# B values and six pairs' B probabilities turned by VectorE and scratch arrays instead of TensorE

**Trace summary.** One profiled execution on the slowest core, in us unless ns is written; L12 is line 12 of the kernel. 1 busy time (PEld: TensorE's weight loads), 2 busy tenths in 40 slices (PEclk: granted clock), 3 DMA queues, 4 the chain that ended last, 5 costly groups with the idle time before them and its releaser, 6 DMA issues.

```text
span 2826.8 us, 45485 instructions
## 1 busy us (share of the span) xinstructions
PE 2811.7 (99%) x13348; PEld 2355.5 (83%) x13348; DVE 1763.2 (62%) x2946; ACT 1301.3 (46%) x2695; POOL 1274.1 (45%) x926
## 2 busy tenths in 40 slices
PE   9999999999999999999999999999999999999998
PEld 7888888888888888888888888888888888888886
DVE  5555679623777777862267666895137766678625
ACT  5444456523444445652244444664235444456521
POOL 5444444444444434444444444444444444344441
PEclk9999999999999999999999999999999999999999
DMA  6444322355555532235565653324464444332442
GB/s 211 132 133 131 95 82 82 111 175 177 169 168 167 163 91 86 86 94 179 172 191 172 174 172 94 86 82 131 156 214 131 131 155 151 89 86 82 137 157 101
DMA packets 298996, 381.26 MB, mean 135 GB/s; under 512 B 120544, under 2 KB 136960, under 8 KB 295168
## 3 DMA queue, kind: packets, MB, share of 16 engines
q1 hardware_dynamic: 295088, 364.04, 43.5%
q10 hardware_dynamic: 3792, 15.73, 1.4%
HBM read 325.14 MB, written 57.70 MB: 135 GB/s over the span
## 4 chain that ended last, share of the span: by engine, by line
PE 98%; DVE 1%; issue 1%; DMA 1%; SPq 0%; POOL 0%; ACTq 0%; ACT 0%; POOLq 0%; DVEq 0%
PE acc L601 68%; PE sc L601 18%; PE pv L601 9%; PE sc L649 2%; PE sc L686 1%; DMA first_x<-in_x_t 0%; DMA values_scratch<-tmp 0%; DMA raw<-in_wall 0%; PE sc L624 0%; ACTq L1073 0%; POOL wl L1317 0%; DVE last_sums L1814 0%; DVE last_sums L1813 0%; SPq L465 0%; DVE s L1564 0%
## 5 line engine op out<-in xcount | busy, mean ns | idle before, releaser
L1317 POOL TENSOR_TENSOR wl<-raw,wh 128x512 fp32r<-128x512 f32 x920 | 1273.4, 1388 | 1509.1 <-ACT wh L943 1503.7
L943 ACT ACTIVATE wh<-raw 128x512 fp32r<-128x512 f32 x920 | 575.7, 630 | 1055.6 <-PE acc L601 728.7
L601 PE MATMUL acc<-xh,wh 128*128 128x512 f32 x2624 | 1034.0, 394 | 1.3 <-DVE xl L1350 1.3
L601 PE MATMUL acc<-xh,wl 128*128 128x512 f32 x2624 | 1022.7, 390 | 0.0
L601 PE MATMUL acc<-xl,wh 128*128 128x512 f32 x2624 | 1022.7, 390 | 0.0
L601 PEld LDWEIGHTS acc<-xh,wl 128*128 128x128 f32 x2624 | 492.6, 188 | 105.3
L601 PEld LDWEIGHTS acc<-xh,wh 128*128 128x128 f32 x2624 | 493.2, 188 | 98.4 <-DVE xl L1350 2.2
L601 PEld LDWEIGHTS acc<-xl,wh 128*128 128x128 f32 x2624 | 493.6, 188 | 94.3
L1350 DVE TENSOR_TENSOR xl<-prob,xh 128x512 f32 x48 | 55.6, 1158 | 236.1 <-ACT xh L943 236.1
L601 PE MATMUL sc<-wh,mixh 128*128 128x512 f32 x496 | 193.5, 390 | 0.1
L601 PE MATMUL sc<-wl,mixh 128*128 128x512 f32 x496 | 193.0, 389 | 0.0
(11 more groups left out here) (220 smaller groups left out, 3591.6 us busy)
## 6 DMA issues: line engine op xcount, KB each, us to landing
raw<-in_wall SPq DMA_DIRECT2D x920, 256.0 KB, 2.7
res_scratch<-res ACTq DMA_DIRECT2D x12, 1024.0 KB, 4.1
res<-res_scratch SPq DMA_DIRECT2D x12, 1024.0 KB, 4.9
res<-in_x SPq DMA_DIRECT2D x8, 1024.0 KB, 7.1
x_scratch<-res SPq DMA_DIRECT2D x8, 1024.0 KB, 5.1
x_t_scratch<-turned SPq DMA_DIRECT2D x128, 64.0 KB, 2.5
prob<-x_t_scratch SPq DMA_DIRECT2D x32, 256.0 KB, 2.8
res<-x_scratch SPq DMA_DIRECT2D x8, 1024.0 KB, 6.1
```

The lines of the kernel that those rows point to most:

```text
L601: return nc.tensor.matmul(o, lhsT, rhs, start=start, stop=stop)
L943: return nc.scalar.activation(o, i, ACT.Copy, scale=scale)
L1317: nc.gpsimd.tensor_tensor(wl[:, s, :], raw[:, s, :], wh[:, s, :].bitcast(F32), ALU.subtract).then_inc(w_lo, 1)
```

**Timings so far.**

| | before |
|---|---|
| time, median of 3 runs | 2829.93 us |
| profiled execution, its own time | 2828.63 us |
| its span | 2826.8 us |
| PE busy | 2811.7 us (99% of the span) |
| DVE busy | 1763.2 us (62%) |
| ACT busy | 1301.3 us (46%) |
| POOL busy | 1274.1 us (45%) |
| DMA, mean over the span | 135 GB/s |

**Reference program.**

```python
h = jnp.einsum('bsd,de->bse', x, w_in)
a_v, a_gate, b_q, b_k, b_v, b_gate, c_q, c_k, c_v, c_gate = jnp.split(h, _split_points(), axis=-1)
a_out = pool_mixer(a_v, a_group_w, a_scale) * jax.nn.silu(a_gate)
b_out = swa_sink_attention(b_q, b_k, b_v, b_sinks) * jax.nn.silu(b_gate)
c_out = chunk_relbias_attention(c_q, c_k, c_v, c_rel_bias) * jax.nn.silu(c_gate)
mix = jnp.concatenate([a_out, b_out, c_out], axis=-1)
y = jnp.einsum('bse,ed->bsd', mix, w_out)
return _layer_norm(DEEPNORM_ALPHA * x + y, ln_gain, ln_bias)
...
# swa_sink_attention, after rotary q and k; kb, vb: own chunk and the one before
s = jnp.einsum('bnqhgd,bnkhd->bnhgqk', qc, kb).astype(jnp.float32) * (B_HEAD_DIM ** -0.5)
...
p = jax.nn.softmax(jnp.concatenate([s, sink], axis=-1), axis=-1)[..., :-1]
o = jnp.einsum('bnhgqk,bnkhd->bnqhgd', p.astype(vb.dtype), vb)
```

**Patch.** TensorE no longer transposes the B values (eight transposes in each step) nor the probabilities of B tiles 0 to 5 (eight for each tile). VectorE turns the 32x32 blocks of the values from their bank into `tmp`, and of the normalised probabilities in place. SyncE then writes the blocks in their places to arrays in DRAM, in four transfers of 64 KB, and reads them back turned. The probabilities' high and low parts are taken from the buffer read back instead of from PSUM. Tiles 6 and 7 of each step still go through TensorE. Scores, attends and sums are called in fours, and the attend of a tile stands later: its first four 1.5 units and its second four 4.5 units into the next tile's work, where the scores' second four also moves two units back. The low part's, exponentials', sums' and gates' places on ScalarE and VectorE move with them.

The core of the diff (initial values of semaphores, the two tiles at the end of a step and the load of the values are left out):

```diff
+            def store_b_values(it):
+                sp.wait_ge(vt_ok, (C_PAIRS + 1) * (it + 1))
+                rows = bval_d[layer(it), CHUNK + half(it) * HALF:CHUNK + (half(it) + 1) * HALF, :]
+                for i in range(4):
+                    sp.dma_start(rows.rearrange("(j a) f -> a j f", a=32)[:, :, 32 * i:32 * (i + 1)],
+                                 tmp[32 * i:32 * (i + 1), :].rearrange("a (j b) -> a j b", b=32)).then_inc(bvals_out, 16)
...
+            def store_prob(it, v, g, u):
+                sp.wait_ge(prob_in[u], v * 16 + (16 * TURNED * it + 16))
+                sp.wait_ge(bs_prob, v * 2 + (2 * B_TILES * it + u + 1))
+                for r in range(4):
+                    sp.dma_start(prob_d[u].rearrange("(j b) q -> b j q", b=32)[:, :, 32 * r:32 * (r + 1)],
+                                 (b_prob, odd_prob)[g][32 * r:32 * (r + 1), u, :, :].rearrange("b c (m a) -> b (c m) a", a=32)
+                                 ).then_inc(prob_out[u], 16)
+            def load_prob(it, v, g, u):
+                sp.wait_ge(prob_out[u], v * 64 + (64 * TURNED * it + 64))
+                sp.dma_start((b_prob, odd_prob)[g][:, u, :, :], prob_d[u].rearrange("(c k) q -> k c q", k=P)
+                             ).then_inc(prob_in[u], 16)
+            def turned_prob(it, v, g, s):
+                if s == 3:
+                    store_prob(it, v, g, 0)
+                if s == 5:
+                    load_prob(it, v, g, 0)
+                    store_prob(it, v, g, 1)
+                if s == 7:
+                    load_prob(it, v, g, 1)
...
-            def b_transpose_values():
-                for c in range(CHUNKS):
-                    last = nc.tensor.transpose(sc[1][:, P * c:P * (c + 1)], v_cols[:, CHUNK * c:CHUNK * c + P], ident[:])
-                last.then_inc(vn_full, 1)
...
                     quarter(0)
                     if first:
                         pe.wait_ge(vt_ok, (C_PAIRS + 1) * (it + 1))
-                        b_transpose_values()
-                    b_scores(it, t * 2, 0)
-                    for s in range(1, 4):
-                        quarter(s)
+                    b_scores(it, t * 2, 0, (0,))
+                    quarter(1, range(0, 2))
+                    if not first:
+                        b_attend(it, t * 2 - 1, 1, (0,))
+                    quarter(1, range(2, 4))
+                    quarter(2)
+                    b_scores(it, t * 2, 0, (1,))
+                    quarter(3)
                     if first:
                         pe.wait_ge(rope_raw, ROTS * it + 2)
                     pe.wait_ge(gate_ok, t * 2 + (MIXES * it + 2 * C_PAIRS + 1))
-                    quarter(4)
-                    b_transpose(it, t * 2, 0, 0)
-                    quarter(5, range(0, 2))
-                    b_transpose(it, t * 2, 0, 1)
-                    quarter(5, range(2, 4))
-                    quarter(6)
-                    quarter(7, range(0, 2))
-                    b_attend(it, t * 2, 0)
-                    quarter(7, range(2, 4))
+                    quarter(4, range(0, 2))
+                    if not first:
+                        b_attend(it, t * 2 - 1, 1, (1,))
+                    quarter(4, range(2, 4))
+                    for s in range(5, 8):
+                        quarter(s)
                     pe.wait_ge(gate_ok, t * 2 + (MIXES * it + 2 * C_PAIRS + 2))
                     quarter(8)
-                    b_scores(it, t * 2 + 1, 1)
-                    for s in range(9, 12):
+                    b_scores(it, t * 2 + 1, 1, (0,))
+                    quarter(9, range(0, 2))
+                    b_attend(it, t * 2, 0, (0,))
+                    quarter(9, range(2, 4))
+                    quarter(10)
+                    b_scores(it, t * 2 + 1, 1, (1,))
+                    quarter(11)
+                    pe.wait_ge(rope_raw, t * 2 + (ROTS * it + 4))
+                    quarter(12, range(0, 2))
+                    b_attend(it, t * 2, 0, (1,))
+                    quarter(12, range(2, 4))
+                    for s in range(13, 16):
                         quarter(s)
-                    pe.wait_ge(rope_raw, t * 2 + (ROTS * it + 4))
-                    quarter(12)
-                    b_transpose(it, t * 2 + 1, 1, 0)
-                    quarter(13, range(0, 2))
-                    b_transpose(it, t * 2 + 1, 1, 1)
-                    quarter(13, range(2, 4))
-                    quarter(14)
-                    quarter(15, range(0, 2))
-                    b_attend(it, t * 2 + 1, 1)
-                    quarter(15, range(2, 4))
                 two_tiles(0, True)
                 with pe.Fori(1, TWOS - 1) as t:
...
+            def b_turned_hi(it, v, g, fours=range(2)):
+                for u in fours:
+                    act.wait_ge(prob_in[u], v * 16 + (16 * TURNED * it + 32))
+                    if not (isinstance(v, int) and v + it == 0):
+                        act.wait_ge(b_pv, v * 2 + (2 * B_TILES * it + u - 1))
+                    copy(b_pth[:, u, :, :], probs(v, g)[:, u, :, :]).then_inc(bt_hi, 1)
...
                         split(it, t * (2 * U_B) + (B0 + U_B + s), s % RING)
                     slot(0)
-                    if first:
-                        used(it, B0 + 7)
-                        if half(it):
-                            copy(v_cols[:, 0:HD], v_tail[:])
-                        else:
-                            copy(v_cols[:, 0:HD], ident[:, 0:HD], scale=0.0)
-                            copy(v_tail[:], v_bank[:, HALF - HD:HALF])
-                        copy(v_cols[:, HD:HD + HALF], v_bank).then_inc(vt_ok, 1)
                     slot(1)
-                    b_low_part(it, t * 2, 0)
+                    b_low_part(it, t * 2, 0, (0,))
+                    if not first:
+                        b_low_rows(it, t * 2 - 1, 1, (0,))
+                    b_exp(it, t * 2, 0, 0)
+                    slot(2)
+                    if not first:
+                        b_turned_hi(it, t * 2 - 1, 1, (1,))
+                    slot(3)
                     if first:
                         if it:
                             act.wait_ge(ln_out, 64 * it)
-                        act.wait_ge(vn_full, it + 1)
-                        copy(bv[:, :, :, 0:HD], vn_bank).then_inc(vh_ok, 1)
-                    b_exp(it, t * 2, 0, 0)
-                    slot(2)
+                        act.wait_ge(bvals_in, 32 * (it + 1))
+                        copy(bv[:, :, :, 0:HD], b_vals_g).then_inc(vh_ok, 1)
+                    b_low_part(it, t * 2, 0, (1,))
+                    slot(4)
+                    if not first:
+                        b_low_rows(it, t * 2 - 1, 1, (1,))
                     b_exp(it, t * 2, 0, 1)
-                    slot(3)
+                    slot(5)
                     if not first:
                         mix_hi(t * 2 + (nb + 2 * C_PAIRS - 1), t * 2 + (MIX_B - 2))
-                    slot(4)
                     used(it, t * (2 * U_B) + (B0 + U_B + 3))
                     tanh_gate(0)
-                    slot(5)
-                    b_hi(it, t * 2, 0)
+                    slot(6)
+                    b_turned_hi(it, t * 2, 0, (0,))
+                    slot(7)
                     if not first:
                         mix_hi(t * 2 + (nb + 2 * C_PAIRS), t * 2 + (MIX_B - 1))
-                    slot(6)
-                    slot(7)
-                    b_low_rows(it, t * 2, 0)
                     slot(8)
                     slot(9)
-                    b_low_part(it, t * 2 + 1, 1)
+                    b_low_part(it, t * 2 + 1, 1, (0,))
+                    b_low_rows(it, t * 2, 0, (0,))
+                    b_exp(it, t * 2 + 1, 1, 0)
+                    slot(10)
+                    b_turned_hi(it, t * 2, 0, (1,))
+                    slot(11)
+                    b_low_part(it, t * 2 + 1, 1, (1,))
                     b_query(it, t * 2 + 2, 0)
-                    slot(10)
-                    b_exp(it, t * 2 + 1, 1, 0)
-                    slot(11)
+                    slot(12)
+                    b_low_rows(it, t * 2, 0, (1,))
                     b_exp(it, t * 2 + 1, 1, 1)
-                    slot(12)
                     slot(13)
-                    b_hi(it, t * 2 + 1, 1)
                     b_query(it, t * 2 + 3, 1)
                     slot(14)
+                    b_turned_hi(it, t * 2 + 1, 1, (0,))
                     slot(15)
-                    b_low_rows(it, t * 2 + 1, 1)
                     used(it, t * (2 * U_B) + (B0 + U_B + 15))
                     tanh_gate(1)
...
-            def b_normalise(it, v, g, fours=range(2)):
+            def b_normalise(it, v, g, fours=range(2), turn=False):
                 for u in fours:
                     n = 2 * g + u
                     dv.wait_ge(bs_exp, v * 2 + (2 * B_TILES * it + u + 1))
                     V_(V.tensor_tensor(mx[:, n, :], psums[:, n, :], esink[:, n, :], ALU.add))
                     V_(V.reciprocal(rinv[:, n, :], mx[:, n, :]))
```

(181 more changed lines are left out.)

**Estimate beforehand.** The prediction took TensorE to bound the kernel: 24.8 us removed, less 1 to 2 us of added transitions and perhaps 1 us of stalls, about 22 us saved. It forecast 2807 us, range 2802 to 2819 us.

**Effect.** New time over old: 1.0254, so slower.

The changed kernel took 2901.10 us (median of 8 runs, 2895.8 to 2909.98) against 2829.26 us for the kernel before (8 runs): 2.5% slower, ratio 1.0254 with a 95% interval of 1.0242 to 1.0266.

A forecast was written before the change was run, and what follows sets the result against it.

The forecast's parts named there:

- the overlap: Whole kernel: work taken off TensorE shortens the run if no new wait opens; added work lies on other engines.
- the round trip through DRAM: Probabilities: four 64 KB stores, 1.8 us each, then a load of some 3 us, landing 2.7 us after ScalarE wants it.
- the ring of weight units: Weights ahead of TensorE: holds about three units, so TensorE should not see ScalarE's 2.7 us wait for the load.
- all other new waits of TensorE: Each step's first tile: small stalls while VectorE turns the values, perhaps 1 us in total.
- 35 us of turns: VectorE: 52 block transposes of 0.68 us each, added to an engine 62% busy, off the bounding engine.
- The price of what was removed: TensorE: 0.45 us per group of four transposes, 21.6 us for 48 groups.
- The split of scores and attends: TensorE: splitting adds transitions of an estimated 0.03 us each, 1 to 2 us in all.
- The 3.2 us for the value transposes: TensorE: removing eight value transposes saves 0.8 us a step, 3.2 us in four steps.
- the 25 us that the removal should bring: TensorE: 48 probability groups and 32 value transposes removed take 24.8 us off the bounding engine.
- The named way to a slower result: SyncE's in-order waits hold back weight loads, 3 us in each of 24 tiles, 72 us, 2877 us; any slower result 0.08.

**Why the prediction was wrong.**

The forecast was 2807 us, 22 us faster; measured were 2901.10 us, 72 us slower than the kernel before. Three parts make up the 72, within 1 us: 57.8 us lost by an order of VectorE's calls, 24.2 us lost by the turns that VectorE took over, and 11.0 us gained by all the rest.

**Main cause.** A tile's attention is handled in two halves of four chunks. An "attend" is the product of one half's probabilities with the values; its low and high rows are then summed on VectorE. VectorE's program put the sum of an odd tile's first four behind the low parts of its second four. The low parts wait for a high part that ScalarE writes after its exponentials; the sum frees a PSUM bank that TensorE needs for the next tile's scores. TensorE therefore stood 2.9 to 3.1 us in each of 12 even tiles, 36 us, and after ten of these waits its granted clock fell to 1.2 GHz, for some 3 us after eight and some 7 us after two, which cost 20 us more. With these two VectorE calls exchanged and nothing else, the kernel took 2843.26 us: 57.8 us of the loss were this order.

**The step that failed first** was the overlap. The prediction counted the round trip through DRAM as the one new wait of any size, let it fall on ScalarE between two weight units, and held that the ring of weight units would keep TensorE from seeing it; all other new waits of TensorE it put at about 1 us. The ring did its part: no wait of TensorE for weights opened. But TensorE is tied to the other engines by PSUM banks too. The prediction followed the new data (probabilities to store, load, high part) and did not follow the bank `pv` from an attend through ScalarE's copy and VectorE's sum to the next scores. The attend stands one and a half units ahead of the scores that reuse the bank, before as after; but before, both fours' low parts were made ahead of the attend and the sum had no such wait before it. The change attends the first four while the second four's low part is still to come, and put that low part between the attend and its sum.

**VectorE's load was taken from the wrong average.** The prediction put 35 us of turns on an engine "62% busy", at no price for TensorE. The 62% are the share of the whole span. In the attention of the first step VectorE was busy 155.97 of 195.10 us, and in the second odd tile 23.56 of 24.68, 95%. Windows of the kernel before (length, then PE, PEld, DVE, ACT and POOL busy, granted clock, DMA):

```profile
349.27:544.37 195.10, 195.10 (x949) 163.68 (x948) 155.97 (x254) 115.56 (x295) 88.59 (x64) 1.00 0.30 86
398.71:423.35 24.64, 24.64 (x122) 20.71 (x121) 20.40 (x31) 14.36 (x37) 11.57 (x9) 1.00 0.34 96
423.35:448.03 24.68, 24.68 (x122) 20.71 (x121) 23.56 (x42) 15.87 (x39) 11.09 (x9) 1.00 0.28 79
```

and of the kernel after:

```profile
390.00:400.00 10.00, 8.82 (x42) 6.86 (x41) 9.64 (x18) 5.17 (x9) 5.75 (x4) 1.00 0.56 142
...
500.00:510.00 10.00, 8.62 (x40) 6.92 (x40) 9.60 (x19) 5.17 (x9) 4.42 (x4) 1.00 0.40 91
```

VectorE is almost full there, and TensorE begins to wait for its queries and low parts. Without the turns the kernel with the exchanged calls took 2819.06 us instead of 2843.26: 24.2 us were the price of the turns, of which TensorE's waits for these products explain 21. They fell from 22.5 us with the turns to 1.4 without; for 5.6 of the 22.5, at the scores of tile 6, the profile names no releaser.

**The price of what was removed was right.** The prediction put a group of four transposes at 0.45 us. With the 48 groups left out and their wait moved to ScalarE, an undisturbed tile became 0.93 to 0.97 us shorter for two groups, 22 to 23 us in all, and the kernel 16.1 us faster. With TensorE's wait for the probabilities kept in place, the same removal brought 2.6 us: in tile 2 of the first step VectorE was 0.60 us ahead of TensorE before the change. The split of scores and attends was small, as forecast: an undisturbed tile took 23.75 us with it, in the changed kernel without turns and with the calls exchanged, and 23.71 without. The 3.2 us for the value transposes were not measured alone.

**The round trip was priced right.** Each store landed in 1.9 to 2.1 us and each load in 3.1 to 3.2 us, where 1.8 and some 3 were assumed. ScalarE waited 36.9 us in 12 places for a load, 3.1 us each where 2.7 were forecast; TensorE waited for none of them directly.

**The named way to a slower result failed as a mechanism.** It had SyncE's waits starve the weight ring by 3 us in each of 24 tiles, 2877 us. Waits of 3 us came, but in 12 tiles and for a PSUM bank; none came for weights.

**What stays open.** Against the 25 us that the removal should bring by the prediction's prices, the changed kernel with the two calls exchanged and the turns left out gained 11.0. Its TensorE stood idle 23.4 us in all, 8.3 more than before, 4.2 of them at tile 6's own transposes. The other 6 us or so are open. A part may be that short waits cost more than the idle time listed for them: in the first step of that run tiles 3 to 5 took together 1.7 us more than three times the 23.75 us of tiles 1 and 2, with 0.8 us of listed waits in them.

**What to carry to other kernels.**

When work leaves the bounding engine, follow every resource it shares with the others, PSUM banks as well as data, from the last reader to the next writer; an in-order engine that frees a bank must not have a wait for something later ahead of that release. Read the load of the engine that takes the work over in windows of that stage, tile by tile: 62% over the span was 95% in one tile. And an idle stretch of TensorE can cost more than itself: here 36 us of waits were followed by 20 us lost at half clock.

**What the runs showed of the hardware that was not expected.**

The half-clock stretch behind a wait was not in the forecast: 20.4 us in all, after ten of the twelve waits of about 3 us, while the attention's waits of 1.6 us and less left the granted clock at 1.00.

VectorE's low parts became dearer where GpSimd was at work. First the group of the kernel before, which reads PSUM (count, busy us, mean ns, idle before), with the low parts of group C's attention in it:

```profile
L1350 DVE TENSOR_TENSOR pt<-sc,pt 128x512 fp32r<-128x512 f32 x80 | 52.1, 683 | 28.9 <-ACT pt L943 28.6
```

Then the kernel after, with six tiles' source in SBUF, beside the turns:

```profile
L1434 DVE TENSOR_TENSOR pt<-odd_scores,pt 128x512 fp32r<-128x512 f32 x24 | 37.0, 1540 | 35.8 <-ACT pt L1014 35.4
L1434 DVE TENSOR_TENSOR pt<-prob,pt 128x512 fp32r<-128x512 f32 x24 | 24.7, 1031 | 29.3 <-ACT pt L1014 29.3
...
L1533 DVE STREAM_TRANSPOSE odd_scores<-odd_scores 128x512 f32<-128x512 f32 x24 | 17.1, 711 | 0.8
L1533 DVE STREAM_TRANSPOSE prob<-prob 128x512 f32<-128x512 f32 x24 | 17.1, 711 | 0.8
```

SBUF alone is not the reason. In the kernel before with the transposes left out, the odd tiles' low parts have both inputs in SBUF too:

```profile
L1354 DVE TENSOR_TENSOR pt<-odd_scores,pt 128x512 fp32r<-128x512 f32 x24 | 15.4, 685 | 0.0
```

Timelines of VectorE's low parts and of GpSimd's (`wl`, of the weights) in the kernel after tell the two cases apart:

```profile
424.84 0.69 DVE L1434 TENSOR_TENSOR pt<-prob,pt 128x512 fp32r<-128x512 f32 x1 [1.12 <-ACT pt L1014]
425.41 4.25 POOL L1401 TENSOR_TENSOR wl<-raw,wh 128x512 fp32r<-128x512 f32 x3 [3.43 <-ACT wh L1014]
...
435.06 3.00 POOL L1401 TENSOR_TENSOR wl<-raw,wh 128x512 fp32r<-128x512 f32 x2 [5.40 <-ACT wh L1014]
435.54 1.37 DVE L1434 TENSOR_TENSOR pt<-prob,pt 128x512 fp32r<-128x512 f32 x1 [0.78 <-ACT pt L1014]
...
533.00 3.00 POOL L1401 TENSOR_TENSOR wl<-raw,wh 128x512 fp32r<-128x512 f32 x2 [4.03 <-ACT wh L1014]
533.43 0.69 DVE L1434 TENSOR_TENSOR pt<-sc,pt 128x512 fp32r<-128x512 f32 x1 [1.10 <-ACT pt L1014]
```

Of the 48 subtractions with both inputs in SBUF, the 12 that began with GpSimd idle took 0.69 us, and the 36 that began while GpSimd wrote a weight's low part took 1.34 to 1.74 us. Four with one input in PSUM (`sc`) began beside such a GpSimd instruction and took 0.69 us all the same. In all it was 61.7 us for 48, where 48 at 683 ns make 32.8. With the turns' 34.2 us VectorE took on 63 us in these two groups, not 35. Other groups became shorter in the new order, so that its busy time over the run rose by 21 us only, from 1763.2 to 1784.2 us. The Trainium skill, "SBUF — State Buffer", section "SBUF: two separate sides", says that VectorE and GpSimd share a pair of ports under an exclusive lock, which a VectorE operation with two SBUF inputs needs against a GpSimd operation that reads SBUF, and on which the loser waits for the whole instruction. All these durations agree with it; no run here took GpSimd's work away.
